# Attention's fp32 matmuls moved from eight places to four between the gate blocks

### What does this kernel compute?

```python
u = rms_norm(h, g_pre_mix[i])
z = u @ w_in[i]
z_glu, q, k, v, z_gate = jnp.split(z, split_at, axis=-1)
# conv branch: glu, depthwise conv of 31 taps, layer_norm, silu, projection
# attention branch: chunks of 64 queries look at 128 keys (their own chunk and the one before)
scores = jnp.einsum('bnqhgd,bnkhd->bnhgqk', qc, kb) * scale
m = jnp.maximum(jnp.max(scores, axis=-1, keepdims=True), sink)
pr = jnp.exp(scores - m)
denom = jnp.sum(pr, axis=-1, keepdims=True) + jnp.exp(sink - m)
out = jnp.einsum('bnhgqk,bnkhd->bnqhgd', pr / denom, vb)
gates = jax.nn.sigmoid(z_gate).reshape(B, S, N_BRANCHES, D)
y = gates[:, :, 0, :] * y_conv + gates[:, :, 1, :] * y_attn
# then: out projection, convolutional feed-forward, per-layer embedding
```

### What does the change do?

The value transposes leave the middle of the first gate block and stand with the first scores; the halo's scores join them there, in bank 5. The first round's transposes stand on either side of the second scores. The first products stand with the halo's transposes and the second round's transposes, which go to banks 0 and 1; the second products stand with the halo's. The halo's steps get semaphores of their own, and ScalarE's and VectorE's calls are put in the matching order. Cut to its core:

```diff
         GA_BANK = 2, 3
         SC = 0
         PV = 4
-        HALO_V = 3
+        T_BANK = PV, SC
+        VT_BANK = 4
+        HALO_BANK = 5
+        HALO_V_AT = 2 * P
...
-            value_rows()
             for j in range(KD_):
                 done(B_GA + j)
+                if j == 1:
+                    value_rows()
                 round_blocks(B_GA + j + LEAD)
                 if j == 1:
                     attend_exp(0)
                     normalise(0)
+                    halo_exp()
                 elif j == 5:
                     transposed_out(0)
                     attend_exp(1)
                 elif j == 6:
-                    attention_round(0)
+                    halo_normalise()
                     normalise(1)
             for j in range(KD_ - 1):
                 done(B_GB + j)
+                round_blocks(B_GB + j + LEAD)
                 if j == 2:
+                    halo_transposed_out()
+                    attention_round(0)
+                    transposed_out(1)
+                elif j == 4:
                     attention_round(1)
-                round_blocks(B_GB + j + LEAD)
-                if j == 1:
-                    transposed_out(1)
-                    halo_exp()
-                    halo_normalise()
-                elif j == 3:
-                    halo_transposed_out()
-                elif j == 4:
                     halo_out()
                 if 4 <= j < 6:
...
             def value_rows():
                 pe.wait_ge(ident_loaded, 16)
                 pe.wait_ge(v_out, 1)
-                pe.wait_ge(rope_done, 4)
-                nc.tensor.transpose(bank(HALO_V, P), v_feat[:, 0:P], ident[:, :])
+                nc.tensor.transpose(ps[:, HALO_BANK, ds(HALO_V_AT, P)], v_feat[:, 0:P], ident[:, :]).then_inc(vt_done, 1)
                 for m in range(1, SUB + 1):
-                    last = nc.tensor.transpose(ps[:, V_BANK, P * (m - 1):P * m], v_feat[:, CH * m:CH * m + P], ident[:, :])
+                    last = nc.tensor.transpose(ps[:, VT_BANK, P * (m - 1):P * m], v_feat[:, CH * m:CH * m + P], ident[:, :])
                 last.then_inc(vt_done, 1)
...
             def scores(i):
                 for s in range(2):
+                    if i == 0 and s == 1:
+                        halo_scores(0)
...
+            def halo_scores(g):
+
+                rows = ds(CH * g, CH)
+                if g == 0:
+                    pe.wait_ge(v_halo_ready, 1)
+                else:
+                    pe.wait_ge(halo_qk, 1)
+                nc.tensor.matmul(ps[0:PAIRS * REACH, HALO_BANK, ds(P * g, P)],
+                                 q_halo[rows].rearrange("p a t -> p (a t)"), kT[rows, 0:2 * CH],
+                                 start=True, stop=True).then_inc(halo_qk, 1)
...
-            def transposes(i):
-                for s in range(2):
-                    pe.wait_ge(pn_ready, 2 * i + s + 1)
-                    if i:
-                        pe.wait_ge(ao_lo, 2 * i + s - 1)
+            def transposes(i, subs=(0, 1)):
+                for s in subs:
+                    pe.wait_ge(pn_ready, 4 if i else s + 1)
+                    if i == 0:
+                        pe.wait_ge(*((v_ready, 1), (halo_exp_done, 1))[s])
                     for a in range(PAIRS):
-                        last = nc.tensor.transpose(ps[:, PV + s, P * a:P * a + P], prob[:, s, a], ident[:, :])
+                        last = nc.tensor.transpose(ps[:, T_BANK[i] + s, P * a:P * a + P], prob[:, s, a], ident[:, :])
                     last.then_inc(t_done, 1)
 
             def products(i):
                 for s in range(2):
                     pe.wait_ge(pt_ready, 2 * i + s + 1)
+                    if i:
+                        pe.wait_ge(ao_lo, s + 1)
+                        if s:
+                            pe.wait_ge(halo_pt, 1)
...
-            gate_a_block(0, value_rows)
-            pe.wait_ge(v_ready, 1)
+            gate_a_block(0)
+            pe.wait_ge(rope_done, 4)
             gate_a_block(1)
             pe.wait_ge(rope_done, PAIRS + 1)
+            value_rows()
             scores(0)
+            halo_scores(1)
             for j in (2, 3, 4, 5):
                 gate_a_block(j)
-            transposes(0)
+            transposes(0, [0])
             scores(1)
+            transposes(0, [1])
             gate_a_block(6)
-            products(0)
             gate_a_block(7)
             gate_b_block(0)
             gate_b_block(1)
+            gate_b_block(2)
+            products(0)
+            halo_transposes()
             transposes(1)
-            halo_scores()
-            gate_b_block(2)
+            gate_b_block(3)
+            gate_b_block(4)
             products(1)
-            gate_b_block(3)
-            halo_transposes()
-            gate_b_block(4)
             halo_products()
             for j in range(5, KD_ - 1):
...
             score_maxima(0)
             gate_a_tile(2)
+            halo_maxima()
...
+            halo_denominators()
...
-            attention_rest(0)
             gate_b_tile(0)
             taps(6)
             gate_b_tile(1)
-            taps(3)
-            halo_maxima()
-            taps(4)
-            halo_denominators()
+            taps(7)
             gate_b_tile(2)
-            taps(3)
-            attention_rest(1)
-            taps(4)
+            taps(7)
             gate_b_tile(3)
+            attention_rest(0)
             taps(6)
             gate_b_tile(4)
-            taps(3)
+            taps(7)
+            gate_b_tile(5)
+            attention_rest(1)
             halo_rest()
-            taps(4)
-            gate_b_tile(5)
             ln_first()
```

More of the change, by code:

```diff
@@ L352, in build_kernel @@
             "qk_done sm_step sm_ready exp_step exp_done den_ready pn_ready t_done pt_ready pv_done ao_hi ao_lo")
+        v_halo_ready, halo_qk, halo_exp_step, halo_exp_done, halo_den, halo_pn, halo_t, halo_pt, halo_pv, halo_hi, halo_lo = sems(
+            "v_halo_ready halo_qk halo_exp_step halo_exp_done halo_den halo_pn halo_t halo_pt halo_pv halo_hi halo_lo")
+        halo_sm = sem("halo_sm")
         gate_a_out, gate_a_sig, gate_b_out, gate_b_sig, part_a_ready, merged, yt_ready, y_hi_ready, y_lo_ready = sems(
@@ L556, in value_rows @@
                 act.wait_ge(vt_done, 1)
-                copy(v_rows[:, 0], bank(HALO_V, P), ACT.Copy)
-                copy(v_rows[:, 1:SUB + 1], four(ps[:, V_BANK]), ACT.Copy).then_inc(v_ready, 1)
+                copy(v_rows[:, 0], ps[:, HALO_BANK, ds(HALO_V_AT, P)], ACT.Copy).then_inc(v_halo_ready, 1)
+                act.wait_ge(vt_done, 2)
+                copy(v_rows[:, 1:SUB + 1], four(ps[:, VT_BANK]), ACT.Copy).then_inc(v_ready, 1)
             def attend_exp(i):
@@ L584, in halo_exp @@
                 n = PAIRS * REACH
-                act.wait_ge(sm_ready, SUB // 2 + 1)
+                act.wait_ge(halo_sm, 1)
                 for g in range(2):
-                    copy(halo_prob[0:n, g], ps[0:n, SC + g, 0:P], ACT.Exp, bias=hs_neg[0:n, g:g + 1], scale=SCALE,
+                    copy(halo_prob[0:n, g], ps[0:n, HALO_BANK, ds(P * g, P)], ACT.Exp, bias=hs_neg[0:n, g:g + 1], scale=SCALE,
                          accum_out=hs_sum[0:n, g:g + 1])
-                copy(hs_sinke[0:n, :], hs_sink[0:n, :], ACT.Exp).then_inc(exp_step, 1)
-                act.wait_ge(exp_step, SUB + 1)
+                copy(hs_sinke[0:n, :], hs_sink[0:n, :], ACT.Exp).then_inc(halo_exp_step, 1)
+                act.wait_ge(halo_exp_step, 1)
                 for g in range(2):
                     last = copy(hs_den[0:n, g:g + 1], hs_sum[0:n, g:g + 1], ACT.Identity, bias=hs_sinke[0:n, g:g + 1])
-                last.then_inc(exp_done, 1)
+                last.then_inc(halo_exp_done, 1)
             def halo_normalise():
                 n = PAIRS * REACH
-                act.wait_ge(den_ready, SUB + 1)
+                act.wait_ge(halo_den, 1)
                 for g in range(2):
                     last = copy(halo_prob[0:n, g], halo_prob[0:n, g], ACT.Copy, scale=hs_rec[0:n, g:g + 1])
-                last.then_inc(pn_ready, 1)
+                last.then_inc(halo_pn, 1)
             def gate_a_sigmoid(half):
@@ L609, in transposed_out @@
                     act.wait_ge(t_done, 2 * i + s + 1)
-                    copy(probT[:, s], four(ps[:, PV + s]), ACT.Copy).then_inc(pt_ready, 1)
+                    copy(probT[:, s], four(ps[:, T_BANK[i] + s]), ACT.Copy).then_inc(pt_ready, 1)
             def attention_round(i):
@@ L618, in halo_transposed_out @@
             def halo_transposed_out():
-                act.wait_ge(t_done, SUB + 1)
-                copy(halo_probT[:, :, :], ps[:, PV, 0:2 * PAIRS * REACH].rearrange("p (g n) -> p g n", g=2),
-                     ACT.Copy).then_inc(pt_ready, 1)
+                act.wait_ge(halo_t, 1)
+                copy(halo_probT[:, :, :],
+                     ps[:, HALO_BANK, ds(PAIRS * CH, 2 * PAIRS * REACH)].rearrange("p (g n) -> p g n", g=2),
```

(40 more changed lines are left out.)

### Where does the old version spend its time?

The page is one execution under the profiler, slowest core; times in us unless marked ns, Lnnn a source line. Parts: engine busy times, 40 slices in busy tenths (PEclk is TensorE's granted clock), DMA queues, the critical chain, the costliest instruction groups (busy, mean ns, idle before and its releaser), DMA issues.

```text
span 385.1 us, 7845 instructions; the slowest of 8 cores (383.4 to 385.1 us)
## 1 busy us (share of the span) xinstructions
PE 378.0 (98%) x3049; PEld 370.1 (96%) x3049; DVE 226.2 (59%) x535; ACT 239.4 (62%) x440; POOL 321.2 (83%) x300
## 2 busy tenths in 40 slices
PE   7999999999999999999999999999999999999996
PEld 4899999999999999999999999999999999999996
DVE  4668989999987733493557777755553002011942
ACT  4758885889587744792764665466665244447741
POOL 2787998399998896996769999999999887799950
PEclk9999999999999999999999999999999999999999
DMA  7997566536455766555665566666657666666211
GB/s 170 318 323 225 163 167 164 163 114 164 156 171 166 172 193 184 165 163 166 171 205 177 173 205 171 185 197 170 195 184 174 202 174 188 194 172 211 56 56 54
DMA packets 20342, 67.58 MB, mean 175 GB/s; under 512 B 2257, under 2 KB 3794, under 8 KB 20306
## 3 DMA queue, kind: packets, MB, share of 16 engines
q1 hardware_dynamic: 18866, 65.61, 58.2%
q10 hardware_dynamic: 1440, 1.48, 1.2%
HBM read 66.03 MB, written 1.05 MB: 174 GB/s over the span
## 4 chain that ended last, share of the span: by engine, by line
PE 92%; DMA 3%; DVE 2%; ACT 1%; SPq 1%; POOL 1%; issue 0%; DVEq 0%
PE ps L875 21%; PE ps L859 18%; PE ps L860 18%; PE ps L863 18%; DMA w_stage<-in_weights 3%; PE ps L1127 3%; PE ps L1128 3%; PE ps L1126 3%; PE ps L1074 1%; PE ps L1069 1%; PE ps L1053 1%; PE ps L1046 1%; PE ps L1047 1%; PE ps L1070 1%; POOL w_lo L434 1%; PE ps L974 1%
## 5 line engine op out<-in xcount | busy, mean ns | idle before, releaser
L434 POOL TENSOR_TENSOR w_lo<-w_stage,w_hi 128x512 fp32r<-128x512 f32 (+1 forms) x294 | 319.2, 1126 | 49.2 <-ACT w_hi L459 39.2
L459 ACT ACTIVATE w_hi<-w_stage 128x1024 fp32r<-128x1024 f32 x114 | 115.5, 1051 | 33.6 <-PE ps L875 19.0
L860 PE MATMUL ps<-y_lo,w_hi 128*128 128x258 f32 (+1 forms) x384 | 94.0, 283 | 0.0
L859 PE MATMUL ps<-y_hi,w_hi 128*128 128x258 f32 (+1 forms) x384 | 93.9, 282 | 0.0
L859 PEld LDWEIGHTS ps<-y_hi,w_hi 128*128 128x128 f32 x384 | 72.8, 190 | 0.0
L860 PEld LDWEIGHTS ps<-y_lo,w_hi 128*128 128x128 f32 x384 | 72.4, 188 | 0.0
L863 PE MATMUL ps<-y_hi,w_lo 128*128 128x258 f32 (+1 forms) x384 | 53.5, 281 | 0.0
L863 PEld LDWEIGHTS ps<-y_hi,w_lo 128*128 128x128 f32 x384 | 49.2, 189 | 0.0
L1317 DVE SCALAR_TENSOR_TENSOR ps<-conv_in,col,ps 128x258 f32<-128x258 f32 x116 | 48.6, 483 | 0.3
L859 PE MATMUL ps<-u_hi,w_hi 128*128 128x258 f32 (+1 forms) x176 | 45.4, 292 | 0.0
L860 PE MATMUL ps<-u_lo,w_hi 128*128 128x258 f32 (+1 forms) x176 | 44.4, 286 | 0.0
(11 more groups left out here) (234 smaller groups left out, 709.2 us busy)
## 6 DMA issues: line engine op xcount, KB each, us to landing
w_stage<-in_weights SPq DMA_DIRECT2D x119, 512.0 KB, 3.7
w_stage<-in_weights SPq DMA_DIRECT2D x6, 256.0 KB, 8.5
x_all<-in_x_pairs SPq DMA_DIRECT2D x3, 384.0 KB, 9.8
out_h<-x_all ACTq DMA_DIRECT2D x8, 128.0 KB, 1.8
p_feat<-in_p SPq DMA_DIRECT2D x1, 256.0 KB, 13.9
x_all<-in_x ACTq DMA_DIRECT2D x1, 224.0 KB, 4.9
x_all<-in_x ACTq DMA_DIRECT2D x1, 192.0 KB, 5.0
col<-in_columns SPq DMA_DIRECT2D x1, 130.0 KB, 12.9
```

The source lines that it names most:

```text
L434: last = nc.gpsimd.tensor_tensor(w_lo[:, slot, part], w_stage[:, slot, part], w_hi[:, slot, part].bitcast(F32), ALU.subtract)
L459: copy(w_hi[:, n % SLOTS], w_stage[:, n % SLOTS], ACT.Copy).then_inc(hi_ready["act"], 1)
L859: nc.tensor.matmul(to, w_hi[:, slot, k], hi[:, k, cols], start=(k == 0), stop=False)
L860: nc.tensor.matmul(to, w_hi[:, slot, k], lo[:, k, cols], start=False, stop=False)
```

### What were the times without the change?

| | |
|---|---|
| time, median of 3 runs (range) | 386.98 us (386.58 to 388.51) |
| profiled execution, its span | 386.88 us, 385.1 us |
| TensorE matmuls busy | 378.0 us (98%) |
| weight loads busy | 370.1 us (96%) |
| VectorE, ScalarE, GpSimd busy | 226.2, 239.4, 321.2 us |
| share of the chain that ended last: TensorE, DMA, VectorE | 92%, 3%, 2% |
| from 60 to 72 us, of 12 us: PE, VectorE, ScalarE, GpSimd | 12.00, 11.35, 8.49, 8.44 us |
| from 82 to 92 us, of 10 us: PE, VectorE, ScalarE, GpSimd | 10.00, 9.66, 9.94, 9.92 us |
| granted TensorE clock, 60 to 113 us | 1.00 |

### What did the forecast say?

TensorE was taken to bound the changed stretch. Saving 0.6 us on returns and 0.1 to 0.2 us on entries, less some 0.2 us of waiting, gave about 0.5 us: 386.98 - 0.5 = 386.5 us, range 385.4 to 387.7.

### Did it help?

Slower: a run takes 2.0% more time than it did.

The changed kernel takes 394.91 us (median of 4 runs, 394.64 to 395.34) against 387.13 us for the kernel before in the same comparison: a ratio of 1.0198, 95% interval 1.0178 to 1.0219. It is slower by 7.8 us. All eight cores show it: spans of 391.5 to 393.6 us in place of 383.4 to 385.1 us.

A forecast was written before the change was run, and what follows sets the result against it.

The forecast's parts named there:

- TensorE bounds the stretch: From the first value transposes to the conv mean, TensorE's matmuls run gapless; only its sequence or a new wait counts.
- The new limit: At the conv mean: VectorE's last LayerNorm addition ends 0.23 us before the mean's matmul; some 0.2 us returns as a wait.
- Three fewer returns from the small matmuls to the gate matmuls: Around the attention stretches among gate matmuls: seven costly returns become four, saving 0.6 us; entries may add 0.1 to 0.2.
- The new wait of the second transposes for the halo's exponentials: Second first-round transposes: exponentials ready at about 77.0 us, TensorE there at about 77.9 us, so the dependency seems to hold.
- The strongest way to slower: ScalarE's halo work before four weight roundings: exponentials and late low halves cost TensorE 2 us or more, near 389 us.

### Why was the prediction wrong?

I forecast 386.5 us, a gain of 0.5 us; it is 394.91 us, a loss of 7.8 us. **The main cause: VectorE's first addition for the LayerNorm mean, two SBUF tiles into a third, took 6.90 us in place of 0.64 us, since GpSimd's run of weight remainders (the low halves of the rounded weights), which went on without a pause from 84.1 to 112.7 us, kept it out to its end.** The conv mean on TensorE waited 5.9 us for it, and the clock that fell meanwhile cost 1.7 us more. With GpSimd held for the three additions, and nothing else changed back, the addition took 1.39 us and the kernel 387.18 us, 1.0007 of the kernel before.

- *TensorE bounds the stretch and only its own sequence or a new wait counts.* Right for the 5.9 us, one new wait. The 1.7 us that the lower clock cost behind the wait are neither, and stood in no term.
- *The new limit is VectorE's last addition for the mean, with about 0.2 us coming back as a wait.* This step failed, and with it the sum. The place was right; the size was 5.9 us. I took the additions to keep their durations when they moved in time; the first one grew by 6.3 us. The trace before had the warning: the two later additions took 1.65 us together while GpSimd ran (0.89 us after the change, with GpSimd standing still), and GpSimd paused 0.44 and 0.55 us just there. It did not show how long a wait could get.
- *Three fewer returns from the small matmuls to the gate matmuls, 0.2 us each, save 0.6 us, and fewer entries 0.1 to 0.2 us.* Mis-sized: about 0.3 us on core 0. The later stretches save, but the halo's scores, put between and behind the two halves of the scores, take 0.31 us each where both took 0.32 us together, and the halved scores take 1.30 in place of 1.09 us.
- *The new wait of the second transposes for the halo's exponentials costs nothing.* Right: TensorE has no wait there.
- *The strongest way to slower is ScalarE falling behind, by that wait and by late weights, near 389 us.* ScalarE did fall behind, but neither of these two waits came. Its lateness worked through GpSimd on VectorE: 3 us of idle copies on ScalarE in the kernel before, with the order on the other engines untouched, held the same addition for 7.28 us and lengthened the spans of cores 0 and 1, with a mean clock of 0.991, by 7.8 and 8.9 us.

Why GpSimd had no pause is shown in part. ScalarE rounded four blocks in a row from 90.0 us, where it had rounded three from 88.6 us before, and the second attention-output block from 100.9 us, where before it was 102.0 us, as the second products now stand behind the fifth block of the second gate and no longer ahead of the fourth. GpSimd began its run 1.8 us later (84.1 against 82.3 us) and found each next block ready. That lateness of ScalarE is enough is shown by the idle copies. That it is the early lag is not: two blocks rounded earlier gave GpSimd pauses of 5.0 and 1.3 us before 91.2 us, and none behind that, and the mean still waited 5.4 us. How much of it is the four roundings and how much the new order on TensorE stays open.

The Trainium skill, page "SBUF — State Buffer", section "Who interferes with whom", states that a VectorE instruction with two SBUF inputs contends with a GpSimd instruction that reads SBUF; in its section "SBUF: two separate sides" the same page of the Trainium skill states that whichever of the two starts first has the shared ports for its whole instruction. The trace agrees on what contends: the convolution's taps with an operand in PSUM took 0.41 us in the same run of GpSimd. On the length the measurement differs: the addition stood behind nine further GpSimd instructions, one every 0.69 us, and not only behind the one that was running.

### What carries over to other kernels?

Before an order is changed, mark each VectorE instruction with two SBUF inputs that the critical engine waits for, and look at what GpSimd does beside it: how long it takes can be set by that neighbour (0.64 or 6.90 us here). Two pauses of about half a microsecond in a nearly full GpSimd stream stood beside the fast additions, and delaying the engine that feeds GpSimd was enough to remove them. Where GpSimd has slack, one wait that holds it for the few additions costs next to nothing (with it the changed kernel took 387.18 us, against 386.96 us before the change); and 0.2 us for each return to the gate matmuls is too little to risk a wait of several microseconds for.

### What did the runs show of the hardware?

VectorE's first or second addition of two SBUF tiles was held over many GpSimd instructions. In four kernels (the changed one; with the first addition moved early; with two blocks rounded earlier; the kernel before with idle copies on ScalarE) it met a run of GpSimd that had gone on for 15 to 23 us and was held to its end: 5.5 to 7.4 us, ending 0.3 us behind the run, on 30 of 32 cores. In a fifth, where GpSimd was made to stop soon, it still had to let one more instruction by. In runs that had begun 1 to 2 us before, such additions were let in at the next gap between two GpSimd instructions and took 0.5 to 0.9 us, however much work GpSimd had ready. The point in GpSimd's instruction at which the addition came does not tell them apart: 0.13 us into one it was held, 0.25 us into one it was let in.

The age of the run does not tell them apart either, as other instructions of the same traces show. Later in the kernel before, VectorE's operations with two SBUF inputs on the residual meet runs of GpSimd that are 4 to 10 us old and have 5 us or more to go. All 64 of them on the eight cores were let in behind the one GpSimd instruction that was running, 0.3 us after its end, and took 1.31 to 1.41 us. Timelines of VectorE and of GpSimd, core 0 of the kernel before:

```profile
204.59 1.41 DVE L1544 SCALAR_TENSOR_TENSOR silu_odd<-acc,col,r_x 128x256 f32<-128x256 f32 x1
206.04 1.40 DVE L1547 TENSOR_TENSOR x_all<-x_all,silu_odd 128x256 f32<-128x256 f32 x1
...
195.66 15.43 POOL L434 TENSOR_TENSOR w_lo<-w_stage,w_hi 128x512 fp32r<-128x512 f32 x12 [3.59 <-ACT w_hi L459]
```

The first of these two was held once in the kernel before with idle copies on ScalarE, 8.9 us into the run, and once in the changed kernel with two blocks rounded earlier (6.35 us), each time on one core, with a mean clock of 0.92, while the seven others let it in. Core 3 of the former:

```profile
218.60 6.36 DVE L1548 SCALAR_TENSOR_TENSOR silu_odd<-acc,col,r_x 128x256 f32<-128x256 f32 x1
...
209.67 15.01 POOL L434 TENSOR_TENSOR w_lo<-w_stage,w_hi 128x512 fp32r<-128x512 f32 x12 [3.60 <-ACT w_hi L459]
```

So being held to the end of a run is not the rule for such an instruction, and being let in is not sure. What decides stays open.

The granted clock of TensorE fell from 1.00 to 0.50 during a wait of 5.9 us and was back about 3.5 us after work began again; this added 1.7 us to a wait of 5.9 us. A wait of 0.4 us at the same place left the clock at 1.00.
